# Retrieval layers on eight cores: four of the last eight value rows summed by VectorE, with two reorderings in the attention between

## What was changed

In each retrieval the value rows that stand 8th, 6th, 4th and 3rd from the end get no diagonal and no product of their own: VectorE sums weight times row into `junk`, and one product with a twin identity adds `junk` to the accumulator just before the last row's product. In layer 0 this comes after VectorE's own-token attention work. The halo's value projection on TensorE, and VectorE's scaling of it, move behind the scores and behind the probabilities; the products of probabilities and values go by halves, the first as soon as the first half is transposed. The first output weights wait for 120 rows added and not 124, the second for no more than that, and the first queries' weights for 127.

```diff
--- before.py
+++ after.py
@@ -61,6 +61,7 @@
 
 OWN_TURNS, HALO_TURNS = [0, 2, 4, 6], [1, 3, 5, 7]
 HALO_AT = HALO_TURNS[0] * TOPK
+BY_VECTOR = (8, 6, 4, 3)
 
 
 COL_GAIN, COL_UB, COL_LNG, COL_LNB, NCOLS = 0, 32, 56, 80, 104
@@ -266,6 +267,14 @@
         def value_due(v):
 
             return WEIGHED + 2 * v
+
+        def by_vector(layer, v):
+
+            return ROUNDS[layer] * TOPK - v in BY_VECTOR
+
+        def by_tensor(layer, v):
+
+            return sum(not by_vector(layer, i) for i in range(v + 1))
 
         def group_of(r):
 
@@ -354,11 +363,11 @@
             attention_constants()
             sp.wait_ge(sem("q_mm"), PH)
             sp.wait_ge(sem("score_mm"), PH)
-            sp.wait_ge(sem("row_added0"), TOPK * PH - 4)
+            sp.wait_ge(sem("row_added0"), TOPK * PH - 8)
             for i in (D_WO, D_WO + 1, D_Q1, D_Q1 + 1, D_Q1 + 3, D_Q1 + 2):
                 dst, loaded, _n = direct_place(i)
-                if i == D_WO + 1:
-                    sp.wait_ge(sem("row_added0"), TOPK * PH - 2)
+                if i == D_Q1:
+                    sp.wait_ge(sem("row_added0"), TOPK * PH - 1)
                 elif i == D_Q1 + 3:
                     sp.wait_ge(sem("q_proj"), 2)
                 elif i == D_Q1 + 2:
@@ -663,6 +672,8 @@
                                          scale=rstd[:, col:col + 1], accum_out=gsum[:, r:r + 1]).then_inc(sem("gate_exp" + n), 1)
 
                 def diagonal(v):
+                    if by_vector(layer, v):
+                        return
                     r, k = drawn(layer, v)
                     if v >= DIAGS:
                         act.wait_ge(sem("row_added" + n), v - DIAGS + 1)
@@ -1023,6 +1034,21 @@
                         at = slice(k + 1 - WEIGHED, k + 1)
                         nc.vector.scalar_tensor_tensor(dots[:, r, at], dots[:, r, at], grec[:, r:r + 1], gates[:, r, at],
                                                        ALU.mult, ALU.mult).then_inc(sem("weight_ready" + n), 1)
+
+            def vector_rows(layer):
+
+                for n, before in enumerate(BY_VECTOR):
+                    v = ROUNDS[layer] * TOPK - before
+                    r, k = drawn(layer, v)
+                    dve.wait_ge(sem(f"weight_ready{layer}"), (TOPK * r + k) // WEIGHED + 1)
+                    dve.wait_ge(sem(f"v_loaded{v % V_RINGS}"), 16 * (v_before(layer, v) + v // V_RINGS + 1))
+                    row, weight = v_row(layer, v), dots[:, r, k:k + 1]
+                    if n == 0:
+                        nc.vector.tensor_scalar(junk[:, :], row, weight, None, ALU.mult).then_inc(sem("vector_rows"), 1)
+                        continue
+                    dve.wait_ge(sem("vector_rows"), len(BY_VECTOR) * layer + n)
+                    nc.vector.scalar_tensor_tensor(junk[:, :], row, weight, junk[:, :], ALU.mult, ALU.add) \
+                        .then_inc(sem("vector_rows"), 1)
 
             def turn(src, c_, s_, dst, rows_, w, table):
 
@@ -1080,7 +1106,7 @@
                 last.then_inc(sem("turned"), 1)
 
             def attention():
-                dve.wait_ge(sem("peer_out0"), 1)
+                dve.wait_ge(sem("row_added0"), TOPK * ROUNDS[0])
                 nc.vector.tensor_copy(x1h, accs[1]).then_inc(sem("x1_halo"), 1)
                 folded_transposed("x1h", 2, 1)
                 dve.wait_ge(sem("attn_root"), 2)
@@ -1105,10 +1131,6 @@
                     link(nc.vector.scalar_tensor_tensor(smax[:, at], smax[:, at], HD ** -0.5, sink[:, at], ALU.mult, ALU.max))
                     nc.vector.tensor_tensor(esink[:, at], sink[:, at], smax[:, at], ALU.subtract)
                     nc.vector.tensor_scalar(nmax[:, at], smax[:, at], -1.0, None, ALU.mult).then_inc(sem("max_ready"), 1)
-                dve.wait_ge(sem("kv_mm"), 4)
-                halo = slice(OWN, P)
-                nc.vector.scalar_tensor_tensor(qkv[halo, 768:1024], accs[1][halo, 0:256], rstd[halo, 7:8], bqkv[halo, 768:1024],
-                                               ALU.mult, ALU.add).then_inc(sem("qkv_ready"), 1)
                 for r in range(2):
                     at = slice(4 * r, 4 * r + 4)
                     dve.wait_ge(sem("prob_exp"), r + 1)
@@ -1117,6 +1139,10 @@
                     nc.vector.tensor_tensor(prob[:, r, :, :], prob[:, r, :, :],
                                             srec[:, at].unsqueeze(2).broadcast_to([P, 4, P]), ALU.mult) \
                         .then_inc(sem("prob_ready"), 1)
+                dve.wait_ge(sem("kv_mm"), 4)
+                halo = slice(OWN, P)
+                nc.vector.scalar_tensor_tensor(qkv[halo, 768:1024], accs[1][halo, 0:256], rstd[halo, 7:8], bqkv[halo, 768:1024],
+                                               ALU.mult, ALU.add).then_inc(sem("qkv_ready"), 1)
                 dve.wait_ge(sem("wo_mm"), 1)
                 nc.vector.tensor_tensor(x2c, x1c, pb[7][:, :], ALU.add).then_inc(sem("x2_ready"), 1)
 
@@ -1130,11 +1156,13 @@
             peer_rstd(0)
             retrieve(0)
             own_attention()
+            vector_rows(0)
             attention()
             folded_transposed("x2", 3, 0)
             peer_rstd(1)
             retrieve(1)
-            dve.wait_ge(sem("peer_out1"), 1)
+            vector_rows(1)
+            dve.wait_ge(sem("row_added1"), TOPK * ROUNDS[1])
             nc.vector.tensor_tensor(x2c, x2c, accs[0], ALU.add).then_inc(sem("out_ready"), 1)
 
 
@@ -1404,20 +1432,34 @@
                 if layer == 0 and v in (8, 16, 24, 32):
                     score(0, 3 + v // 8)
 
+            def vector_rows(layer, acc_):
+
+                pe.wait_ge(sem("vector_rows"), len(BY_VECTOR) * (layer + 1))
+                for half in range(2):
+                    mm = nc.tensor.matmul(acc_[OWN * half:OWN * half + OWN, :], twin[:, 0:OWN],
+                                          junk[:, 512 * half:512 * half + 512], start=False, stop=False)
+                mm.then_inc(sem(f"row_added{layer}"), len(BY_VECTOR))
+
             def add_rows(layer):
 
                 n, last = f"{layer}", ROUNDS[layer] * TOPK - 1
                 for v in range(last + 1):
                     later_query(layer, v)
-                    pe.wait_ge(sem("diag_ready" + n), v + 1)
+                    if by_vector(layer, v):
+                        if layer == 0:
+                            own_attention(v)
+                        continue
+                    acc_ = accs[0 if layer else v // OWN_ROWS]
+                    if v == last:
+                        vector_rows(layer, acc_)
+                    pe.wait_ge(sem("diag_ready" + n), by_tensor(layer, v))
                     pe.wait_ge(sem(f"v_loaded{v % V_RINGS}"), 16 * (v_before(layer, v) + v // V_RINGS + 1))
-                    acc_ = accs[0 if layer else v // OWN_ROWS]
                     for half in range(2):
 
                         mm = nc.tensor.matmul(acc_[OWN * half:OWN * half + OWN, :], diag[v % DIAGS],
                                               v_row(layer, v)[:, 512 * half:512 * half + 512],
                                               start=layer == 1 and v == 0, stop=v in (OWN_ROWS - 1, last))
-                    mm.then_inc(sem("row_added" + n if v < last else "peer_out" + n), 1)
+                    mm.then_inc(sem("row_added" + n), 1)
                     if layer == 0:
                         own_attention(v)
 
@@ -1506,25 +1548,25 @@
                         mm = nc.tensor.matmul(pb[6][OWN * z:OWN * z + OWN, 0:2 * HD], x_[:, k % 4, k // 4, :],
                                               kv[:, k, 2 * HD * z:2 * HD * z + 2 * HD], start=k == 0, stop=k == KT - 1)
                 mm.then_inc(sem("kv_mm"), 1)
-                keys_or_values(accs[1][OWN:P, 0:256], x_, kv, KT)
-
                 pe.wait_ge(sem("turned"), 2)
                 nc.tensor.transpose(pb[5][:, 0:P], halo_turned, ident[:, :]).then_inc(sem("k_tr"), 1)
                 pe.wait_ge(sem("k_T"), 2)
                 scored(1).then_inc(sem("qk_mm"), 1)
+                keys_or_values(accs[1][OWN:P, 0:256], x_, kv, KT)
                 for r in range(2):
                     pe.wait_ge(sem("prob_ready"), r + 1)
                     for b in range(4):
                         mm = nc.tensor.transpose(pb[4 + r][:, P * b:P * b + P], prob[:, r, b, :], ident[:, :])
                     mm.then_inc(sem("prob_tr"), 1)
                 pe.wait_ge(sem("qkv_ready"), 5)
-                pe.wait_ge(sem("prob_T"), 2)
-                for z, bank in enumerate((pb[6], mids[0])):
-                    for r in range(2):
+                for r in range(2):
+                    pe.wait_ge(sem("prob_T"), r + 1)
+                    for z, bank in enumerate((pb[6], mids[0])):
                         at = HD * SLOTS + 256 + HD * (2 * z + r)
                         mm = nc.tensor.matmul(bank[HD * r:HD * r + HD, 0:256], qkv[:, at:at + HD],
                                               prob_T[:, r, :, OWN * z:OWN * z + OWN], start=True, stop=True)
```

(3 more changed lines are left out.)

## The computation

```python
def token_block(args):
    xc, ic, gc = args
    u_sel = expert_u[ic]
    a = jax.nn.gelu(jnp.einsum('td,thkd->thk', xc, u_sel)) * gc
    v_sel = expert_v[ic]
    return jnp.einsum('thk,thkd->td', a, v_sel)
...
x = x + chunk_gmlp(...)              # layer 0
x = x + peer_layer(h, ...)
x = x + window_sink_attention(h, ...)  # layer 1
x = x + peer_layer(h, ...)
```

## The kernel as it stood

| | |
|---|---|
| time, median of 3 runs (lowest to highest) | 873.29 us (870.61 to 879.49) |
| profiled execution: time, span of the slowest core | 869.02 us, 867.3 us |
| spans of the 8 cores | 853.1 to 867.3 us |
| busy TensorE, VectorE, ScalarE, GpSimd | 65%, 57%, 25%, 49% |
| HBM traffic over the span | 311 GB/s |
| chain that ended last | DMA 60%, PE 14%, DVE 12%, POOL 8% |
| value-row products (L1417) from streamed buffers and arena | 166.1 and 135.2 us busy |
| gathers of u rows, of v rows (L472, L482) | 192, and 106 + 86, issue to landing 17.8 and 20.4 / 20.1 us |

### Its profile

One profiled execution on the slowest core, in us unless ns is written; L12 is line 12 of the kernel. 1 busy time (PEld: TensorE's weight loads), 2 busy tenths in 40 slices (PEclk: granted clock), 3 DMA queues, 4 the chain that ended last, 5 costly groups with the idle time before them and its releaser, 6 DMA issues.

```text
span 867.3 us, 8230 instructions; the slowest of 8 cores (853.1 to 867.3 us)
## 1 busy us (share of the span) xinstructions
PE 559.6 (65%) x2855; PEld 218.9 (25%) x2855; DVE 495.8 (57%) x1105; ACT 220.9 (25%) x463; POOL 424.5 (49%) x448
## 2 busy tenths in 40 slices
PE   4899999867575354434434389878774555555566
PEld 2457965433221010100000033213342100000111
DVE  4857899486586786868784500201268455453442
ACT  4655855223111201120220042210331202001110
POOL 6211560066576565655665756550027755554550
PEclk9899989988676555555555599999797555555557
DMA  9999959999999999999999999997969999999994
GB/s 270 341 335 322 312 185 312 326 329 309 331 328 338 320 328 326 326 330 321 341 329 323 323 332 325 331 333 259 328 227 315 332 311 322 295 328 314 333 315 180
DMA packets 62258, 270.63 MB, mean 312 GB/s; under 512 B 7395, under 2 KB 7779, under 8 KB 58378
## 3 DMA queue, kind: packets, MB, share of 16 engines
q0 software_dynamic: 55856, 202.76, 71.5%
q1 hardware_dynamic: 6362, 67.36, 23.5%
HBM read 269.83 MB, written 0.26 MB: 311 GB/s over the span
## 4 chain that ended last, share of the span: by engine, by line
DMA 60%; PE 14%; DVE 12%; POOL 8%; issue 5%; ACT 2%; POOLq 0%; DVEq 0%; ACTq 0%
DMA arena<-in_u_table,arena 45%; DMA raw<-in_v_table,arena 7%; DMA arena<-in_v_table,arena 7%; DVE arena L1012 4%; PE mid L1194 3%; POOL arena L472 3%; DVE wsp L746 3%; PE pair L1208 2%; PE acc L1417 2%; POOL raw L482 2%; POOL arena L482 1%; PE bank L1226 1%; PE acc L1260 1%; DMA arena<-in_v_bias 1%; PE bank L1534 1%
## 5 line engine op out<-in xcount | busy, mean ns | idle before, releaser
L472 POOL DMA_INDIRECT arena<-in_u_table,arena x192 | 185.1, 964 | 271.5 <-DVE arena L1012 134.4
L1417 PE MATMUL acc<-raw,arena 128*64 128x512 f32 x424 | 166.1, 872 | 128.4 <-DMA raw<-in_v_table,arena 113.5
L1012 DVE SCALAR_TENSOR_TENSOR arena<-arena,mid 128x1024 f32<-128x1024 f32 x128 | 156.0, 1219 | 127.6 <-DMA arena<-in_u_table,arena 123.8
L1417 PE MATMUL acc<-arena 128*64 128x512 f32 x344 | 135.2, 871 | 105.9 <-DMA arena<-in_v_table,arena 104.8
L482 POOL DMA_INDIRECT raw<-in_v_table,arena x106 | 101.7, 960 | 43.0 <-PE acc L1417 24.6
L679 ACT ACTIVATE arena<-arena 128x4 f32<-128x4 f32 x48 | 9.9, 205 | 405.4 <-DVE arena L1012 405.4
L746 DVE TENSOR_TENSOR wsp<-raw,wsp 128x2048 bf16<-128x2048 f32 x36 | 86.9, 2444 | 21.6 <-ACT wsp L513 21.6
L482 POOL DMA_INDIRECT arena<-in_v_table,arena x86 | 84.0, 977 | 29.0 <-issue 16.6
L1417 PEld LDWEIGHTS acc<-raw,arena 128*64 128x64 f32 x424 | 31.9, 176 | 253.7 <-issue 203.5
L1417 PEld LDWEIGHTS acc<-arena 128*64 128x64 f32 x344 | 25.6, 176 | 203.1 <-issue 175.0
L1012 DVE SCALAR_TENSOR_TENSOR arena<-arena,pair 128x1024 f32<-128x1024 f32 x48 | 58.5, 1218 | 31.4 <-DMA arena<-in_u_table,arena 30.9
(11 more groups left out here) (274 smaller groups left out, 603.2 us busy)
## 6 DMA issues: line engine op xcount, KB each, us to landing
raw<-in_stream SPq DMA_DIRECT2D x25, 2048.0 KB, 15.0
wsp<-in_stream SPq DMA_DIRECT2D x5, 2048.0 KB, 20.3
arena<-in_u_table,arena POOLq DMA_INDIRECT x192, 17.8
raw<-in_stream SPq DMA_DIRECT2D x4, 512.0 KB, 10.8
raw<-in_v_table,arena POOLq DMA_INDIRECT x106, 20.4
arena<-in_v_table,arena POOLq DMA_INDIRECT x86, 20.1
xres<-in_x_main SPq DMA_DIRECT2D x1, 512.0 KB, 4.1
arena<-in_mix_main POOLq DMA_DIRECT2D x1, 512.0 KB, 13.2
```

What stands on the lines that cost most here:

```text
L472: pool.indirect_dma_start(u_rows[g % U_RING], None, u_tables[layer], bass.IndirectOffsetOnAxis(ap=expert[:, r, k:k + 1], axis=0)) \
L1012: nc.vector.scalar_tensor_tensor(u_rows[g % U_RING], u_rows[g % U_RING], 1.0, x_, ALU.mult, ALU.mult, accum_out=dots[:, r, k:k + 1]).then_ ...
L1417: mm = nc.tensor.matmul(acc_[OWN * half:OWN * half + OWN, :], diag[v % DIAGS], v_row(layer, v)[:, 512 * half:512 * half + 512], start=laye ...
```

## Expected

The prediction took the arrival of value rows, not TensorE, to bound the ends of both retrievals. Its terms, +2.5 +1.5 +3 -3.5 = +3.5 us on 873.3, gave a forecast of 876 us, range 868 to 884.

## Measured

Run time went up by 1.4%.

| | kernel before | changed kernel |
|---|---|---|
| time, median of 5 runs (lowest to highest) | 873.29 us (870.61 to 879.49) | 887.03 us (883.24 to 898.50) |
| ratio, 95% interval | | 1.0144 (1.0104 to 1.0184) |
| profiled spans of the 8 cores | 853.1 to 867.3 us | 867.9 to 885.2 us |

The kernel became slower by 1.4%: faster by over 1% had 0.08, slower by over 1% 0.22. The time lies above the range of 868 to 884. Now and then the cores of one half of the chip are granted a lower clock and the run is some per cent longer (898.50 us here, 904.21 and 887.61 us further down): such a run counts in a median and not in a ratio.

The account below looks back on a forecast made before the run.

Parts of the forecast that it names:

- The main cause: End of first retrieval: output weights sent some 5 us sooner share trailing transfer engines with last rows; +3 us, from 0 to 9.
- The ends of both retrievals are bound by the arrival of rows and not by TensorE: Last rows come 1.27 us apart, products 1.08 us long; taking rows off TensorE removes products already hidden behind the arrival.
- The extra product (the fold) and a clock left at half in the second retrieval: Second retrieval's end: fold delays last row about 0.9 us; at half clock fold and last row cost 0.9 each more; +2.5 us.
- The same in the first retrieval: First retrieval's end: the folding product holds back the last row by about 0.9 us; put at +1.5 us in all.
- The attention: Value projection behind scores gains 0.8 us, split value products about 0.7, a clock kept up perhaps 2; sum -3.5 us.
- the four terms: Second retrieval +2.5 us, first retrieval +1.5, early output weights +3, attention -3.5; together +3.5 us.
- The other side: Whole kernel: output weights collide with nothing, clock stays full in both tails, attention gains all it can; 868 us.

## Review

### Why the prediction missed the size, and where it was right

**The main cause, mis-sized.** The change sends the output weights off when 120 rows of the first retrieval are added and not 124. The prediction put that at 3 us, out of 0 to 9, with no working for either figure. That is the step that failed. With the weights early and nothing else changed the kernel took 890.59 us against 872.88, ratio 1.0200: 17.7 us. With everything changed but the weights it took 876.40 us, against 887.03 for the whole change. So the early weights cost about 10.6 us of the 13.7 that the change lost, more than the 9 allowed at most, and they are the main cause.

The mechanism was the one named: the weights run on the transfer engines that still carry the last value rows. Its size was not. The runs show four things in its place. (The way from row 116 below runs from a product that TensorE does at the twelfth row from the end of the first retrieval to VectorE's copy of the finished halo tokens, 15.6 us before, mean of 8 cores.)

- The weights take more than their share of an engine. In the trace of the run with both transfers early, the last busy engine served one packet of a row, 4 KB in 0.16 us, and one of weights, 16 KB in 0.61 us, in strict turns. A row has eight packets on each engine, so one behind such turns takes 6.2 us (8 x 0.77) and not 1.27; two products lay 6.2 us apart there. The Trainium skill, "DMA: Bandwidth & Descriptors", section "Queues, rings and completion order", says that each engine goes round its queues and changes only at the end of a packet. The trace agrees on the turns. By that page a typical packet holds 9 to 17 descriptors; what the trace records is a turn after every single piece of 4 or 16 KB, and the measurement decides.
- So both the size of the pieces and the bytes count. With both transfers early the way from row 116 grew by 13.6 us; with the same 4 MB cut into pieces of 4 KB, as the rows' are, by 6.9 us; with 2 MB early in large pieces, by 7.4 us.
- A row is complete only when its last engine is. With the weights alone early, 0.06 of the engines were busy from 616 to 620 us while the row's product waited until 618.27: one engine of sixteen held up the whole accumulation.
- TensorE ran dry meanwhile. In the same run it did nothing from 605.5 to 612.1 us, its granted clock went from 1.00 to 0.50, and the rows that came at last took 1.98 us and not 1.08.

Why the weights cost 17.7 us alone and 10.6 us in the whole change isn't settled. The way from row 116 shows the same: 13.6 us more by the weights alone, 8.4 (26.8 less 18.4) in the whole change. In the profiled execution of the changed kernel two of the eight cores had the stretch in only 20.4 and 21.6 us, the others in 25.6 to 32.0.

**The ends of both retrievals are bound by the arrival of rows and not by TensorE: right.** With VectorE's rows and the fold alone the kernel took 877.12 us against 871.71, ratio 1.0056, slower and not faster: taking products off TensorE bought nothing. Near the end of the changed kernel (core 5) two products that are two rows apart start 2.54 us apart, at 869.39 and 871.93 us: 1.27 us a row, as before, though TensorE had half of them left.

**The extra product (the fold) and a clock left at half in the second retrieval: right.** +2.5 us was predicted; the way from VectorE's last dot to its last sum went from 12.8 to 15.0 us, and to 15.1 with VectorE's rows alone. The fold costs 0.9 us at full clock, as on a core where the three last products began at 866.46, 867.34 and 868.20 us. In the changed kernel only one core had all three at full clock; on six of the eight the clock was at half when the fold came, and it began 1.7 us after the product ahead of it.

**The same in the first retrieval: too small.** +1.5 us was predicted, a microsecond less than for the second; with VectorE's rows alone the way from row 116 to the halo copy went from 15.6 to 18.2 us, 2.6 more, as much as in the second. On core 5 the clock fell here too: the fold took 1.98 us and the last product 1.59, where one took 1.08 before.

**The attention: right in kind, a microsecond too large.** -3.5 us was predicted: 0.8 for halo keys that no longer wait behind the value projection, 0.7 for the value products by halves, 2 for the clock. With the new order alone the kernel took 870.51 us against 872.88, ratio 0.9971, and the attention 24.0 us and not 26.5. On core 5 the wait of the halo keys fell from 0.82 to 0.06 us, and the output products from 8.32 to 7.09 us: the projection stands where TensorE had been idle, and the granted clock at the start of the output products was 1.00 and not 0.55. What the halves gave was not measured by itself.

**The sum.** From 873.3 us the four terms give 876.8, put down as 876. The other side, 868 us, does not follow from them: with no cost for the weights and full clock in both tails (two folds, 1.8 us) an attention gain of 3.5 gives 871.6. Neither bears on the miss, which is above the range. The ratios of the attention's order and of VectorE's rows give 0.9971 x 1.0056 = 1.0027; both together, with the weights late, gave 1.0041 (1.0022 to 1.0059). The terms other than the weights came to +0.5 us in the prediction (+2.5, +1.5 and -3.5) and to 3.5 us in the run (876.40 less 872.88); the weights were put at 3 us and cost 10.6 in the whole change.

### What to carry to other kernels

Before a bulk transfer is issued sooner, look at what small transfers are still on their way: if the next step waits for the last of them, the bulk can delay them by more than its fair share, the more so the larger its pieces (here a row that takes 1.27 us alone came 6.2 us after the last one between pieces of 16 KB, and 2.6 to 2.8 us after it, once 5.7, between pieces of 4 KB). And before work is taken off an engine at the end of a stage, see whether its products are back to back there, or each behind a short wait of constant length: in the second case the arrival sets the pace, a merged product only stands in the way of the last one, and the idle time can cost the clock (both together 2.2 to 2.6 us in each retrieval here).

### What the runs showed of the hardware that was not expected

- The last five rows of the second retrieval, where no weights are on the way, come 1.23 to 1.27 us apart on core 5 in all five kernels that leave every row to TensorE. A row is 512 KB, so 32 KB on each of 16 engines; 32.8 KB in 1.26 us is 26 GB/s, and 26 GB/s is also what one engine (0.06 of the share) moved between 616 and 620 us in the run with the weights alone early. So the pace is that of one engine at its own full speed.
- A bulk transfer doesn't bite at once. With the weights alone early, issued at 600.55 us, the first packet of them ran at 601.63 and the rows kept their pace until 604.41; the next, due at 605.7, came at 612.1. With small pieces, issued at 595.35, the row at 599.17 was on time and the one due at 600.4 came at 601.7. The kernel before issued its first weights 3.9 us ahead of the last row's product, and their first packet ran at 599.23, 2.5 us later: as late as that, they cost nothing that the trace shows.
- A half-clock stretch outlives its cause: with small pieces TensorE entered the attention at half clock, its first products took 3.68 us, where they had taken 1.97 before, and the attention 29.4 us against 26.5. It need not: with large pieces the last rows ran at half clock too, but the last two came together, the clock was back at 1.00 from 623.3 us on, the same first products took 1.97 us, and the attention 26.7.
